# Second block's mixer: VectorE's updates of the inverse, the gate rows and two slab splits change places

**Profiler page.** One profiled execution on the slowest core, in us unless ns is written; L12 is line 12 of the kernel. 1 busy time (PEld: TensorE's weight loads), 2 busy tenths in 40 slices (PEclk: granted clock), 3 DMA queues, 4 the chain that ended last, 5 costly groups with the idle time before them and its releaser, 6 DMA issues.

```text
span 3169.5 us, 41154 instructions
## 1 busy us (share of the span) xinstructions
PE 3020.1 (95%) x16748; PEld 2611.7 (82%) x16748; DVE 1963.4 (62%) x2080; ACT 1622.7 (51%) x1752; POOL 33.1 (1%) x32
## 2 busy tenths in 40 slices
PE   8999999999999999998889988799999999999997
PEld 6889998887889998878778877678888878888886
DVE  5557665455566665556565466644675477558888
ACT  4456754454456754445444344344564365446775
POOL 0000000000000000000100001000000000000000
PEclk9999999999999999998999989899999999999999
DMA  6544445554544445552135521065685577458995
GB/s 234 185 161 148 147 173 190 192 193 159 190 157 147 147 176 188 188 192 109 67 141 187 198 95 67 33 259 184 242 303 197 180 284 282 178 193 298 358 356 209
DMA packets 84848, 601.23 MB, mean 190 GB/s; under 512 B 9408, under 2 KB 10176, under 8 KB 13120
## 3 DMA queue, kind: packets, MB, share of 16 engines
q1 hardware_dynamic: 80928, 586.75, 50.0%
q10 hardware_dynamic: 3744, 11.95, 1.0%
HBM read 597.61 MB, written 1.05 MB: 189 GB/s over the span
## 4 chain that ended last, share of the span: by engine, by line
PE 89%; DVE 7%; ACT 3%; issue 1%; DMA 0%; ACTq 0%; DVEq 0%; SPq 0%
PE actb L518 51%; PE acc L518 24%; PE dveb L518 12%; DVE wl L1974 2%; ACT wh L1282 2%; PE dveb L720 1%; PE dveb L676 1%; PE dveb L617 1%; DVE x L2019 0%; PE acc L839 0%; DVE mix_r L2212 0%; DVE U L2557 0%; DVE nrm L2089 0%; DMA con<-const 0%; DVE mix L2690 0%
## 5 line engine op out<-in xcount | busy, mean ns | idle before, releaser
L1974 DVE TENSOR_TENSOR wl<-raw,wh 128x2048 fp32r<-128x2048 f32 x407 | 932.6, 2293 | 576.4 <-ACT wh L1282 573.5
L518 PE MATMUL actb<-wh,x 128*128 128x512 f32 (+2 forms) x3888 | 1109.7, 366 | 26.3 <-DVE x L2019 14.6
L1282 ACT ACTIVATE wh<-raw 128x2048 fp32r<-128x2048 f32 x407 | 778.0, 1913 | 472.9 <-PE acc L518 236.9
L518 PEld LDWEIGHTS actb<-wh,x 128*128 128x128 f32 x3888 | 708.2, 190 | 145.6 <-issue 15.0
L518 PE MATMUL acc<-wh,x2m 128*128 128x512 f32 x2104 | 691.2, 398 | 19.8 <-DVE x2m L2129 9.4
L518 PE MATMUL actb<-wl,x 128*128 128x512 f32 (+1 forms) x1944 | 709.6, 365 | 0.0
L518 PEld LDWEIGHTS acc<-wh,x2m 128*128 128x128 f32 x2104 | 396.0, 188 | 103.4 <-DVE wl L1974 11.3
L1974 DVE TENSOR_TENSOR wl<-mix,wh 128x2048 fp32r<-128x2048 f32 x150 | 343.8, 2292 | 175.5 <-ACT wh L1282 172.3
L518 PEld LDWEIGHTS actb<-wl,x 128*128 128x128 f32 x1944 | 370.0, 190 | 56.0
L518 PE MATMUL acc<-wl,x2m 128*128 128x512 f32 x1052 | 411.0, 391 | 0.0
L1282 ACT ACTIVATE wh<-mix 128x2048 fp32r<-128x2048 f32 x150 | 287.5, 1917 | 175.8 <-PE acc L518 90.7
(11 more groups left out here) (372 smaller groups left out, 2787.8 us busy)
## 6 DMA issues: line engine op xcount, KB each, us to landing
raw<-stream SPq DMA_DIRECT2D x293, 1024.0 KB, 4.8
mix<-experts SPq DMA_DIRECT2D x150, 1024.0 KB, 4.8
raw<-experts SPq DMA_DIRECT2D x114, 1024.0 KB, 4.8
gain<-rows_w ACTq DMA_DIRECT2D x16, 512.0 KB, 4.0
mix<-const ACTq DMA_DIRECT2D x1, 1216.0 KB, 6.9
ht<-x_t SPq DMA_DIRECT2D x1, 1024.0 KB, 6.6
mix<-gmlp_w ACTq DMA_DIRECT2D x2, 512.0 KB, 4.8
out<-ht SPq DMA_DIRECT2D x2, 512.0 KB, 2.6
```

The lines of the kernel that those rows point to most:

```text
L518: return pe.matmul(out, lhs, rhs, start=start, stop=stop, skip_group_check=True)
L1282: go(wh[:, d * SLAB:(d + 1) * SLAB], raw_at(m), ACT.Copy).then_inc(S["hi_done"], c.one("hi_done"))
L1974: TT(wl[:, d:d + SLAB], raw_at(m), asf(wh[:, d:d + SLAB]), ALU.subtract).then_inc(S["lo_done"], c.one("lo_done"))
```

**Starting point.**

| | before |
|---|---|
| time, median of 3 | 3172.55 us |
| the profiled execution | 3171.33 us |
| its span | 3169.5 us |
| TensorE busy | 3020.1 us (95%) |
| VectorE busy | 1963.4 us (62%) |
| ScalarE busy | 1622.7 us (51%) |
| chain that ended last, TensorE's share | 89% |

**Computes.**

```python
def token_mixer(x, w_in, ...):
    h = x @ w_in
    a_u, a_v, b_qkv, b_z, b_beta, b_a, c_q, c_k, c_v = jnp.split(h, offs, axis=-1)
    y_a = gmlp_spatial_gate(jax.nn.gelu(a_u), jax.nn.gelu(a_v), a_ln_g, a_ln_b, a_ws, a_bs)
    b_qkv = jax.nn.silu(causal_dwconv_2(b_qkv, conv_w))
    b_q, b_k, b_v = jnp.split(b_qkv, [B_DIM, 2 * B_DIM], axis=-1)
    y_b = gated_deltanet(b_q, b_k, b_v, b_z, b_beta, b_a, b_a_log, b_dt_bias, b_norm_g)
    y_c = dilated_attention(rope(c_q), rope(c_k), c_v)
    return jnp.concatenate([y_a, y_b, y_c], axis=-1) @ w_out

def gated_deltanet(...):
    beta = jax.nn.sigmoid(beta_logit)
    g = -jnp.exp(a_log) * jax.nn.softplus(a_logit + dt_bias)
    gc = jnp.cumsum(chunk(g), axis=-1)
    decay = jnp.exp(jnp.where(lower, gc[..., :, None] - gc[..., None, :], -jnp.inf))
    m = jnp.where(strict, jnp.einsum('bhnid,bhnjd->bhnij', k_beta, kc) * decay, 0.0)
    sol = lax.linalg.triangular_solve(eye + m, rhs, left_side=True, lower=True, unit_diagonal=True)
    ...
```

**Modification.** On VectorE, in each level, the subtraction from X and XT comes ahead of the slab split, in level 2 also ahead of the attention scores of the first block, and in level 3 ahead of the maxima of the second block's scores, whose masked sum stays where it was. The gate rows come ahead of the convolution of the first key slab. On VectorE the first mixer's entry splits one slab more, and on ScalarE the split of the key slabs moves ahead of the gates. ScalarE's exponentials of the scores each move one level back.

```diff
@@ ScalarE, layer2
                 k0 = take()
+                ahead(k0 + 2)
                 act.wait_ge(S["gate_abs"], c.next("gate_abs"))
...
                 go(rows2b[0:4, 2 * T:3 * T], rows2[0:4, 3 * T:4 * T], ACT.Ln, bias=1.0).then_inc(S["gate_ln"], c.one("gate_ln"))
-                ahead(k0 + 2)
                 k1 = take()
...
                            ACT.Sqrt, bias=eps[:, 1:2]).then_inc(S["gv_std"], c.one("gv_std"))
-                        exps(0)
                         tap(n, 4, 0, acc[:, 2, :])
                     if level == 3:
+                        exps(0)
                         conv_silu(4, 0)
-                        exps(1)
                         tap(n, 5, 1, acc[:, 3, :])
...
                     if level == 4:
+                        exps(1)
                         conv_silu(5, 1)
@@ VectorE, layer2
                 n = take()
-                conv_rest(2, 0, dveb[:, 1, :])
                 dve.wait_ge(S["gate_ln"], c.next("gate_ln"))
...
                 last.then_inc(S["rows_ready"], c.one("rows_ready"))
+                conv_rest(2, 0, dveb[:, 1, :])
                 ahead(n + 2)
...
                         norm_gmlp(l)
-                        scores_in(0, 0, t2("dmask", 0, P), None, acc)
                     if level == 3:
                         dve.wait_ge(S["qsum_full"], c.next("qsum_full"))
                         TS(qsc, acc[:, 3, 0:8], float(P) * EPS, float(P) * EPS * EPS, ALU.mult, ALU.add).then_inc(S["qs_ready"], c.one("qs_ready"))
                         conv_rest(4, 0, acc[:, 2, :])
-                        scores_in(1, 1, t2("dmask", P, 2 * P), None, acc)
-                        if l == LAYERS - 1:
-                            split_small()
+                        scores_masked(1, 1, t2("dmask", P, 2 * P), acc)
...
-                    if level < 6:
-                        ahead(n + 2)
                     if level > 1:
                         dve.wait_ge(S["x_new"], c.own("x_new"))
                     for ch in range(2):
                         if level < 6:
                             TT(c8(X, ch), c8(X, ch), bank_in(), ALU.subtract).then_inc(S["x_new"], c.one("x_new"))
                         TT(c8(XT, ch), c8(XT, ch), bank_in(), ALU.subtract).then_inc(S["x_new"], c.one("x_new"))
+                    if level == 2:
+                        scores_in(0, 0, t2("dmask", 0, P), None, acc)
+                    if level == 3:
+                        scores_max(1, 1, None)
+                        if l == LAYERS - 1:
+                            split_small()
+                    if level < 6:
+                        ahead(n + 2)
@@ VectorE, ahead of the two layers of the second block
             if layers2:
+                ahead(c.get("slab") + 1)
                 dve.wait_ge(S["tab_in"], 16)
```

**Outcome.** Change in run time: -1.1%.

The changed kernel takes 3138.09 us (median of four, 3136.33 to 3138.58) against 3171.91 us before on the same chip: 33.8 us less, a ratio of 0.989 with a 95% interval of 0.9879 to 0.9902.

A forecast was written before the change was run, and what follows sets the result against it. TensorE was taken to bound the kernel, held up by VectorE in the second block's two mixers. 29 us of waits plus 5 of slowed work, minus 5, 2 and 2, gave about 25 us less: 3147.5 us, range 3136 to 3160.

The forecast's parts named there:

- 29.2 us of waits: TensorE's waits in the second block's two mixers: 8.7 and 12.0 us for updates, 4.5 for a slab's low part, 4.0 for gate rows.
- The give-backs: Losses set against the gain: 5 us at level 2's small sums, 2 at the column copy, 2 in level 6.
- the small sum: Level 2: it frees a score bank for level 3's projection; TensorE arrives sooner and waits some 2.5 us per mixer.
- ScalarE's column copy: Second mixer: the freed 4.0 us end on this copy, which already costs 2.3 us in the first, losing 2 us.
- the split left behind level 5: Both mixers: the slab split deferred behind level 5's updates may cost another 2 us in level 6.
- The term that was mis-sized: Both mixers: product bursts slowed after TensorE's waits, counted as about 5 us of extra gain.
- the 4.0 us of the second mixer: TensorE's wait for the gate rows in the second mixer, on the path, to be freed by earlier splits and gate rows.
- the 2.28 us split: VectorE's slab split in the levels; the change puts the updates ahead of it and of score maxima, removing no work.
- The slower side: Next levels: deferred splits and maxima delay VectorE's evictions, TensorE idles, slowed bursts grow; near 3181 us, slower by over 0.2% 0.03.

**Why the prediction was right in direction and short in size.**

The forecast was about 25 us less (3147.5 us, in a range of 3136 to 3160). The kernel took 33.8 us less (3138.1), which is inside the range and near its lower end.

The main cause: inside the levels of the inverse, VectorE's updates of X and XT are what TensorE waits for, and putting them ahead of the slab split, the scores and the maxima took those waits away. With the new order in the levels alone the kernel took 3150.6 us against 3172.1, 21.6 of the 33.8 us. The new order at the mixers' starts brought 8.3 us alone, and 12 us on top of the levels.

- **The waits were read rightly.** The prediction counted 29.2 us of waits in the two mixers, 20.7 for updates and 8.5 at the starts. In the changed kernel's trace every one of these rows is gone, and some 6 us of others have come.
- **The give-backs were partly there.** It expected to lose 9 us again, and lost 5.9. About 2.5 us per mixer were to go to the small sum that now stands behind scores and split: it is 1.8 us in each. The second mixer was to lose 2 us on ScalarE's column copy: 2.3 us. Level 6 was to lose 2 us to the split left behind level 5: nothing, since level 6 and the output take 42.6 us in both kernels. VectorE had been idle there for 2.58 us before its first eviction, and the 2.29 us split fitted into that.
- **The term that was mis-sized is the clock.** The prediction put about 5 us on products that run slowly behind a wait. TensorE is busy 10.7 us less in the changed kernel for the same products. Where it had waited 3.7 us in level 3, its granted clock was then 0.50, which is 1.2 of 2.4 GHz, and a burst of 16 products took 3.76 us for 2.02. With products of no use put into that wait of the old kernel, so that VectorE is as late as before but TensorE is busy for most of the time, the kernel got 7.0 us faster (3165.1 for 3172.1); nothing else was touched. That shows the clock as a cause of its own, and its size fits the busy time saved from level 3's updates to level 4's, about 7 us in both mixers; the other 3.9 us of busy time went from the first mixer's start. The prediction priced the burst behind the wait; it left out that the next burst was slow as well (3.79 us for 2.05) and that the one behind that took 2.28 us for 1.95, the granted clock being 0.85 from 1548 to 1562 us, and that the first mixer's start had run at 0.75 from 1443.5 to 1455.9 us, behind its 4.5 us wait. The Trainium skill, on its page "TensorE: Matmul & The Clock Gate", section "What's actually happening", says that the low clock is the default and that activity releases it; the 0.50 behind the wait and the 1.00 with work in it agree.
- **The sum with the measured terms.** 29.2 of waits, plus 10.7 of clock, less 3.6 for the small sums and 2.3 for the column copy, gives 34.0 us; the two mixers shrank by 33.7. Against the forecast sum, the clock adds 5.7 us and the smaller give-backs 3.1.
- **At the start one of the two moves did nothing.** The prediction let the earlier splits and the gate rows' new place free the 4.0 us of the second mixer together. With the rows put back behind the convolution, and the earlier slab splits kept, the kernel took 3136.7 us, no longer than the whole change. What is left to free that wait is ScalarE's split of the key slabs, now ahead of the gates, though that move was not run alone: before, convolution and gate rows stood behind a slab split of VectorE's for which ScalarE came late, and VectorE idled 5.41 us for it. The order of rows and convolution is worth nothing that these runs show. Whether the 4.5 us of the first mixer's start went by ScalarE's earlier split or by the slab that VectorE splits ahead of the mixer was not separated.
- **The levels' gain is split between the slab split and the scores.** The prediction put the updates ahead of the 2.28 us split and of the score maxima, without saying what each is worth. With the start changed and the levels as before the kernel took 3164.8 us (8.3 us less than its kernel before); with scores, maxima and the small split moved behind the updates as well, and ScalarE's exponentials with them, 3148.6 (23.5 us less); with the slab split moved too, 3138.1. So, moved in this order, the scores and maxima bring about 15 us and the split 10.5. With the split alone in front, the waits for updates were 5.7 us in each mixer, none over 2.3.
- **The parts may not add up, and the clock would be the link.** The start alone brought 8.3 us, the levels alone 21.6, both 33.8; the gap of 3.9 us is within the intervals of the two runs. With the start alone the waits in the levels were those of before, 8.7 and 12.0 us, but in the one execution that was traced, the slowest of eight, products behind level 2's wait of 2.5 us ran slowly, 3.24 us for 16 where the old kernel had 2.02. With the waits gone, the granted clock was 1.00 in levels 2 to 6 of both mixers. Why the same wait did cost clock in one program and not in the other isn't shown by these runs.
- **The slower side didn't come.** The prediction's other outcome, 3181 us, stood without a sum: the deferred splits and maxima were to make TensorE wait in every next level. They delay nothing there but the small sum. Behind level 3's updates VectorE had been idle for 5.06 us in the first mixer of the old kernel before its next work came from TensorE, and the maxima and the split take 3.7; in the changed kernel that work follows on them at once, and TensorE has no wait there.

**What to carry to other kernels.**

Where one engine updates state that another needs at once, put the update first in its queue and the work for later slabs behind it; look in the trace for the idle time that follows, and move into it only what fits. Count a wait of TensorE at more than its length: the row behind it, with its products slower than their like, belongs to its price, and here that was a third of the gain. When several moves free one wait, undo them one by one before crediting any, since the one with the plainest name (the gate rows) was worth nothing.

**What the runs showed of the hardware that was not expected.**

The granted clock of TensorE fell after some waits of a length and not after others of the same length. After 2.55 us in level 2 the 16 products took 2.02 us (kernel before); after 2.54 us in the run with the start alone, 3.24 us; after 2.56 us in the run with work in level 3's wait, 3.10 us; after 2.27 us in level 3 with the split put back, 3.53 us. In the changed kernel a wait of 2.29 us at the first mixer's start, with eight short products on 4 rows ahead of it, is followed by a stretch at 0.72 (columns as in the windows above); the kernel before has the same wait there, and 0.72 from 1455.9 to 1462 us:

```profile
1435.50:1450.40 14.90, 12.70 (x103) 12.10 (x102) 12.29 (x21) 9.95 (x16) 0.00 (x0) 1.00 0.47 167
1450.40:1456.50 6.10, 6.01 (x37) 6.02 (x38) 2.37 (x2) 3.47 (x5) 0.00 (x0) 0.72 0.38 129
1456.50:1501.70 45.20, 44.24 (x345) 41.18 (x344) 29.33 (x51) 25.43 (x31) 6.56 (x4) 1.00 0.32 115
```

The ten times of the run with work in the wait spread over 6.5 us (3163.46 to 3169.94), the four of the changed kernel over 2.3 us. That the wider spread comes from where the clock falls is argued from one trace, not shown.
